# Taking the first and last LayerNorm of a tile with tokens on the partitions, in a four-layer decoder trunk on eight cores

### What is the reference?

```python
mod = silu(c) @ w_c + b_c                      # per sequence, not per token
shift, scale, gate = split(mod, 3)
h = layer_norm(x) * (1 + scale) + shift        # the "first" norm of a layer
u = h @ w_in                                   # 1024 -> 8192
...                                            # conv + RG-LRU branch, short-conv branch
merged = sigmoid(g_a) * o_a + sigmoid(g_b) * o_b
res = ALPHA * x + gate * (merged @ w_o)
x_new = layer_norm(res) * ln_g + ln_b          # the "last" norm of a layer
```

### What does the change do?

The first norm of a tile (layer 0) is computed on rows as they come from memory: tokens on partitions, bn_stats and bn_aggr on VectorE, one ScalarE pass that normalizes, transposes on TensorE, and an eviction that applies scale and shift and writes HN (H and HE in the plan, in halves of 256 tokens). Tile 0 is staged in the unused half of X. The raw x that the residual needs is loaded and transposed later (X). The sample tokens keep the old path. The last norm of tiles 2 and 3 is taken the other way round (E): X is transposed into PSUM, statistics are taken there, and normalize, gain and bias are applied on rows that go straight to the output. The plan's order changes with it, also of the modulation units M.

```diff
@@ -307,6 +307,7 @@
     class Ring:
         def __init__(self, name, n, w, dt=F32):
             t = sb(name, [128, n * w], dt)
+            self.t = t
             self.ap = [t[:, i * w:(i + 1) * w] for i in range(n)]
             self.b = [Buf(f"{name}{i}") for i in range(n)]
             self.n = n
@@ -344,6 +345,10 @@
         lt["io"] = 1 - k
         return k, LT[:, k * 1024:(k + 1) * 1024], LTB[2 * k:2 * k + 2]
 
+    STA = sb("STA", [128, 4, 12])
+    MV = sb("MV", [128, 4, 2])
+    RS = sb("RS", [128, 4, 2])
+    STB = [Buf(f"ST{i}") for i in range(2)]
     LNR = sb("LNR", [128, 4, 512])
     LNRB = [Buf(f"LNR{i}") for i in range(4)]
     F32R = mybir.dt.float32r
@@ -369,56 +374,60 @@
         return r
 
 
-    plan = [("IN",), ("X", 0)]
-    plan += [("M", 0, u) for u in range(8)]
-    plan += [("LN0", 0)]
+    def spread(base, extra):
+        out = []
+        for i, x in enumerate(base):
+            out += x
+            out += extra.get(i, [])
+        return out
+
+    plan = [("IN",), ("H", 0, 0), ("H", 0, 1)]
+    plan += [("M", 0, u) for u in (0, 4, 1, 5, 2, 6, 3, 7)]
+    plan += [("HE", 0, 0), ("HE", 0, 1)]
     for (ta, tb) in ((0, 1), (2, 3)):
         for l in range(DEPTH):
-            first = l == 0 and ta == 0
-
-            if ta == 2 and l == 0:
-                late = [("LN", 1, DEPTH - 1), ("Y", 1), ("X", 3), ("LN0", 3)]
-            elif first:
-                late = []
+            last = l == DEPTH - 1
+
+            ex1 = {}
+            if ta == 0 and l == 0:
+                ex1 = {0: [("H", 1, 0)], 2: [("HE", 1, 0), ("XS",), ("H", 1, 1)],
+                       4: [("HE", 1, 1), ("LN0",)], 5: [("M", 0, 8), ("M", 0, 9)],
+                       6: [("X", 1), ("M", 0, 10), ("M", 0, 11)]}
+            elif l == 0:
+                plan += [("LN", 1, DEPTH - 1)]
+                ex1 = {0: [("H", 3, 0)], 3: [("HE", 3, 0), ("H", 3, 1)], 5: [("HE", 3, 1)], 6: [("Y", 1)]}
             else:
-                late = [("LN", tb, l - 1)]
-            s1 = [[("A", ta, l, c)] for c in range(NCH)]
-            if first:
-                for u in range(8, 12):
-                    s1[u - 8].append(("M", 0, u))
-                s1[2].append(("X", 1))
-                s1[4].append(("LN0", 1))
+                plan += [("LN", tb, l - 1)]
+            if ta == 0:
+                ex1[6] = ex1.get(6, []) + [("SL", l)]
+            if ta == 2 and l > 0:
+                ex1[4] = [("PO", l - 1)]
+            plan += [("G", l)] + spread([[("A", ta, l, c)] for c in range(NCH)], ex1)
+
+            ex2 = {}
             if ta == 0 and l < DEPTH - 1:
                 for i in range(6):
-                    s1[1 + i].append(("M", l + 1, i))
+                    ex2[i] = [("M", l + 1, 2 * i), ("M", l + 1, 2 * i + 1)]
+            if l == 0:
+                ex2[5] = ex2.get(5, []) + [("X", ta)]
+                if ta == 2:
+                    ex2[2] = [("X", 3)]
+            plan += spread([[("A", tb, l, j), ("BA", ta, l, j), ("BB", ta, l, j)] for j in range(NCH)], ex2)
+            plan += [("P3", ta, l, jj) for jj in range(4)]
+
+            ex3 = {}
+            if not last:
+                plan += [("LN", ta, l)]
+            elif ta == 0:
+                plan += [("LN", 0, l)]
+                ex3 = {0: [("H", 2, 0)], 1: [("HE", 2, 0), ("H", 2, 1)], 3: [("HE", 2, 1)], 5: [("Y", 0)]}
+            else:
+                ex3 = {0: [("E", 2, 0)], 2: [("E", 2, 1)], 4: [("PO", l)]}
             if ta == 0:
-                s1[6].append(("SL", l))
-            if ta == 2 and l > 0:
-                s1[4].append(("PO", l - 1))
-            plan += [("G", l)] + late
-            for x in s1:
-                plan += x
-
-            s2 = [[("A", tb, l, c)] for c in range(NCH)]
-            if ta == 0 and l < DEPTH - 1:
-                for i in range(6):
-                    s2[1 + i].append(("M", l + 1, 6 + i))
-            for j in range(NCH):
-                plan += s2[j]
-                plan += [("BA", ta, l, j), ("BB", ta, l, j)]
-            plan += [("P3", ta, l, jj) for jj in range(4)]
-
-            plan += [("LN", ta, l)]
-            if l == DEPTH - 1:
-                plan += [("Y", ta)]
-                if ta == 0:
-                    plan += [("X", 2), ("LN0", 2)]
-            for j in range(NCH):
-                plan += [("BA", tb, l, j), ("BB", tb, l, j)]
-                if j == 4 and ta == 0:
-                    plan += [("SO", l)]
+                ex3[4] = [("SO", l)]
+            plan += spread([[("BA", tb, l, j), ("BB", tb, l, j)] for j in range(NCH)], ex3)
             plan += [("P3", tb, l, jj) for jj in range(4)]
-    plan += [("LN", 3, DEPTH - 1), ("Y", 3), ("PO", DEPTH - 1)]
+    plan += [("E", 3, 0), ("E", 3, 1)]
 
     def units_of(at):
         k = at[0]
@@ -539,14 +548,128 @@
             view = pst[:, h * 512:(h + 1) * 512].rearrange("p (c r) -> p c r", r=128)[:, :, 0:nrows]
             cp("act" if h else "dve", dst(4 * h), view, [bb[h]], dstb(4 * h))
 
+    def load_rows(src, r, o, n):
+        pst, bb = rows_T(src, r)
+        evict_T(pst, bb, r, lambda c: X[:, c:c + 4, o:o + r], lambda c: [XB[cc][n] for cc in range(c, c + 4)])
+
     def load_x(t):
-        for (n, c0, W, kind) in parts(t):
-            nb, src, r = (4, xp_d, 128) if kind == "p" else (1, xs_d, 64)
-            for tb in range(nb):
-                r0 = t * 512 + tb * 128 if kind == "p" else 0
-                pst, bb = rows_T(src[r0:r0 + r, :], r)
-                o = c0 + tb * 128
-                evict_T(pst, bb, r, lambda c: X[:, c:c + 4, o:o + r], lambda c: [XB[cc][n] for cc in range(c, c + 4)])
+        for tb in range(4):
+            r0 = t * 512 + tb * 128
+            load_rows(xp_d[r0:r0 + 128, :], 128, (t % 2) * 512 + tb * 128, t % 2)
+
+    def load_xs():
+        load_rows(xs_d[:, :], 64, 1024, 2)
+
+    def flat(sl):
+        return sl.rearrange("p a b -> p (a b)")
+
+    def stats(srcs, h, i, srcB):
+        k = 2 * h + i
+        for q in range(2):
+            P.add("dve", lambda e, q=q: e.bn_stats(out=STA[:, k, 6 * q:6 * q + 6], in_=srcs[q]), [srcB[q]], [STB[h]],
+                  cost=0.6, lat=0.16)
+        P.add("dve", lambda e: e.bn_aggr(out=MV[:, k, :], in_=STA[:, k, :]), [STB[h]], [STB[h]], cost=0.12, lat=0.16)
+
+    def rstd(h, eps):
+        k = 2 * h
+        act(RS[:, k:k + 2, 0:1], MV[:, k:k + 2, 1:2], AF.Sqrt, [STB[h]], [STB[h]], bias=float(eps))
+        P.add("dve", lambda e: e.reciprocal(out=RS[:, k:k + 2, 0:1], in_=RS[:, k:k + 2, 0:1]), [STB[h]], [STB[h]],
+              cost=0.12, lat=0.16)
+        stt(RS[:, k:k + 2, 1:2], MV[:, k:k + 2, 0:1], -1.0, RS[:, k:k + 2, 0:1], ALU.mult, ALU.mult, [STB[h]],
+            [STB[h]])
+
+    hs = {}
+
+    def entry(t, h):
+        slots = []
+        for tb in (2 * h, 2 * h + 1):
+            if t == 0:
+                sl = X[:, 2 * tb:2 * tb + 2, 512:1024]
+                sB = [XB[2 * tb][1], XB[2 * tb + 1][1]]
+                key = f"st{tb}"
+            else:
+                k, io, sB = next_io()
+                sl = io.rearrange("p (a b) -> p a b", b=512)
+                key = f"io{k}"
+            src = xp_d[t * 512 + tb * 128:t * 512 + tb * 128 + 128, :].rearrange("r (a b) -> r a b", b=512)
+            P.add("sp", lambda e, sl=sl, src=src: e.dma_start(out=sl, in_=src), writes=sB, dma=key, cost=0.5, lat=2.2,
+                  xfer=1.6)
+            slots.append((sl, sB))
+            i = tb % 2
+            stats([sl[:, q, :] for q in range(2)], h, i, sB)
+        rstd(h, LN_EPS)
+        for i in range(2):
+            sl, sB = slots[i]
+            act(sl, sl, AF.Identity, sB + [STB[h]], sB, bias=RS[:, 2 * h + i, 1:2], scale=RS[:, 2 * h + i, 0:1])
+        hs[t, h] = slots
+
+    def entry_evict(t, h, two):
+        n = t % 2
+        for q in range(2):
+            pr = next_pair()
+            for cc in range(4):
+                c = 4 * q + cc
+                bk = 2 * pr + cc // 2
+                o = (cc % 2) * 256
+                for i in range(2):
+                    sl, sB = two[i]
+                    transpose(bank(bk)[:, o + i * 128:o + i * 128 + 128], sl[:, c // 4, (c % 4) * 128:(c % 4) * 128 + 128],
+                              IDN[:, :], reads=[sB[c // 4], IDNB], writes=[BANKB[bk]])
+            for cc in range(4):
+                c = 4 * q + cc
+                bk = 2 * pr + cc // 2
+                o = (cc % 2) * 256
+                hn = HN[:, c, n * 512 + h * 256:n * 512 + h * 256 + 256]
+                src = bank(bk)[:, o:o + 256]
+                rd = [BANKB[bk], modb(0, c), modb(0, 8 + c)]
+                if cc < 2:
+                    act(hn, src, AF.Identity, rd, [HNB[c][n]], bias=MOD[:, 0, c, 0:1], scale=MOD[:, 0, 8 + c, 0:1])
+                else:
+                    ew("dve", lambda e, hn=hn, src=src, c=c: e.tensor_scalar(
+                        out=hn, in0=src, scalar1=MOD[:, 0, 8 + c, 0:1], scalar2=MOD[:, 0, c, 0:1], op0=ALU.mult,
```

(54 more changed lines are left out.)

### What does the profiler show before the change?

One profiled execution on the slowest core, in us unless ns is written; L12 is line 12 of the kernel. 1 busy time (PEld: TensorE's weight loads), 2 busy tenths in 40 slices (PEclk: granted clock), 3 DMA queues, 4 the chain that ended last, 5 costly groups with the idle time before them and its releaser, 6 DMA issues.

```text
span 3169.2 us, 56255 instructions; the slowest of 8 cores (3149.3 to 3169.2 us)
## 1 busy us (share of the span) xinstructions
PE 2869.1 (91%) x15902; PEld 1400.0 (44%) x16192; DVE 2118.7 (67%) x3581; ACT 1995.4 (63%) x3293; POOL 1350.7 (43%) x2174
## 2 busy tenths in 40 slices
PE   4889998999989999889886989999999999998987
PEld 2444444444544445444444434443444444443443
DVE  3686657766578765877745766678666866686654
ACT  3677637775477764777534766567664865486642
POOL 2455414554245641454411554336432554255421
PEclk9999998999999999999998999999999999999998
DMA  8969958799588994768755778877887788767873
GB/s 165 172 110 158 148 95 148 128 162 152 89 149 133 155 156 86 135 119 141 124 117 129 126 133 146 138 124 130 148 149 120 127 144 151 138 115 119 150 134 77
DMA packets 115697, 423.08 MB, mean 133 GB/s; under 512 B 12889, under 2 KB 13017, under 8 KB 115394
## 3 DMA queue, kind: packets, MB, share of 16 engines
q0 software_dynamic: 109440, 398.51, 75.2%
q1 hardware_dynamic: 5954, 20.95, 1.9%
HBM read 807.54 MB, written 10.32 MB: 258 GB/s over the span
## 4 chain that ended last, share of the span: by engine, by line
PE 74%; DVE 8%; issue 7%; ACT 6%; DMA 3%; POOL 2%; DVEq 0%; ACTq 0%; POOLq 0%; SPq 0%
PE PS L513 68%; PE PS L653 2%; DVE X L492 2%; PE PS L656 2%; DMA LT<-xp 2%; DVE PXA L499 1%; ACT L477 1%; PE PS L520 1%; DMA yp<-LT 1%; DMA WB<-wmain 1%; POOL PTI L492 1%; ACT X L477 1%; ACT PXA L477 1%; DVE PTR L780 1%; DVE LT L492 0%
## 5 line engine op out<-in xcount | busy, mean ns | idle before, releaser
L513 PE MATMUL PS<-HN,WB 128*128 128x512 bf16 (+1 forms) x10036 | 1931.7, 345 | 114.2 <-ACT PTAB L477 14.0
L513 PEld LDWEIGHTS PS<-HN,WB 128*128 128x128 bf16 x10240 | 858.8, 99 | 1092.5 <-issue 194.8
L443 POOL DMA_DIRECT2D WB<-wmain x704 | 397.4, 565 | 1151.9 <-PE PS L513 722.7
L499 DVE SCALAR_TENSOR_TENSOR PXA<-PAX,PRM,PXA 128x512 f32<-128x512 f32 x384 | 334.4, 875 | 92.5 <-ACT PXA L477 79.6
L477 ACT ACT_TABLE_LOAD x267 | 342.6, 1283 | 72.9 <-PE PS L513 50.5
L499 DVE SCALAR_TENSOR_TENSOR PTAB<-PTAB,PS 128x512 f32<-128x512 f32 x256 | 173.7, 683 | 238.3 <-PE PS L513 198.9
L477 ACT ACTIVATE LNR<-X 128x512 fp32r<-128x512 f32 (+1 forms) x320 | 168.5, 548 | 217.4 <-PE PS L656 165.0
L477 ACT ACTIVATE PTAB<-PS 128x512 f32<-128x512 f32 x256 | 150.9, 594 | 222.5 <-PE PS L513 210.2
L513 PE MATMUL PS<-YB,WB 128*128 128x512 bf16 (+1 forms) x1264 | 254.7, 343 | 8.3 <-DVE STAB L499 5.3
L513 PE MATMUL PS<-YA,WB 128*128 128x512 bf16 (+1 forms) x1254 | 253.3, 342 | 4.9 <-issue 2.4
L513 PE MATMUL PS<-MG,WB 128*128 128x512 bf16 (+1 forms) x1257 | 237.5, 346 | 20.5 <-DVE MG L492 13.4
(11 more groups left out here) (122 smaller groups left out, 3601.2 us busy)
## 6 DMA issues: line engine op xcount, KB each, us to landing
WB<-wmain POOLq DMA_DIRECT2D x704, 512.0 KB, 7.3
WB<-wc POOLq DMA_DIRECT2D x48, 512.0 KB, 10.0
LT<-xp SPq DMA_DIRECT2D x16, 512.0 KB, 4.9
yp<-LT SPq DMA_DIRECT2D x16, 512.0 KB
WG<-wmain POOLq DMA_DIRECT2D x8, 512.0 KB, 11.9
LT<-sst SPq DMA_DIRECT2D x4, 384.0 KB, 6.4
sso<-LT SPq DMA_DIRECT2D x4, 384.0 KB
LT<-prm SPq DMA_DIRECT2D x1, 256.0 KB, 8.7
```

What stands on the lines that cost most here:

```text
L443: P.add("pool", lambda e, dst=WB[slot], srcd=seq[j]: e.dma_start(out=dst[:, :], in_=srcd), writes=[WBB[slot]], dma=f"wb{slot}", cost=0.6, ...
L499: return ew("dve", lambda e: e.scalar_tensor_tensor(out=out, in0=in0, scalar=scalar, in1=in1, op0=op0, op1=op1), out, [in0, in1], reads, w ...
L513: ins = e.matmul(out, l_, r_, start=(i == 0), stop=(i == n - 1))
```

### How long did it take before?

| what | us or share |
|---|---|
| time of the kernel, median of 3 | 3173.61 (3169.98 to 3397.39) |
| time of the profiled execution | 3170.77 |
| span of its slowest core | 3169.2 (cores: 3149.3 to 3169.2) |
| TensorE busy | 2869.1 (91%) |
| VectorE, ScalarE, GpSimd busy | 2118.7 (67%), 1995.4 (63%), 1350.7 (43%) |
| share of the chain that ended last in matmuls of L513 | 68% |
| weight loads (queue 0) | 398.51 MB, 75.2% of 16 transfer engines |
| loads and stores of rows (queue 1) | 20.95 MB, 1.9% |
| first input projection starts | 63.76 |
| granted TensorE clock of the core, mean | 0.967 |

### Faster or slower?

Change in run time: -0.67%.

The changed kernel takes 0.9933 of the time of the kernel before (95% interval 0.9911 to 0.9955): faster by 0.7%. Its profiled execution took 3148.93 us against 3170.77, its slowest core 3147.2 against 3169.2. Every ratio here compares only executions in which no die ran at a lower clock, and of a profile in which one did only the other die is read.

The account below looks back on a forecast made before the run. The prediction took TensorE to bound nearly the whole kernel, the change acting where it idles. Savings of 6 (start net of reload) + 14 (middle) + 3 (modulation units) + 7 (last norm of tile 2) + 8 (tail) = 38 us gave 3136 us, range 3095 to 3168.

Parts of the forecast that it names:

- the middle: First norms of tiles 1 to 3: 12 us more TensorE work against 12 idle us at the switch and 14 of stalls; net 14 saved.
- the last norm of tile 2: End of the kernel: this norm, spread among projections, gives 7 us.
- the start: Before the first projection: tile 0's x skips two staging buffers, statistics on ones go; projection near 46 us, not 63: 18 saved.
- the modulation units: Middle of the kernel: moving them to the stage with fewer weights per microsecond may give 3 us.
- the tail: Behind the last projection: transposes, statistics, four chained GpSimd adds and a store take near 26 us instead of 34, 8 saved.
- The price of the raw reload: Tile 0's later raw load: 32 more transposes, 4 x 1.94 us, and some 4 us for loads; leaves the start net 6.

### Why was the prediction right, and which of its steps failed?

The time forecast was 3136 us, in a range of 3095 to 3168, most likely within 2%. The kernel became 0.7% faster, about 22 us of the 38 expected, so direction and range held. The size was in part luck. Of the forecast's five terms, those for the tile switch with the other norms in the middle and for the last norm of tile 2 had the right mechanism; the terms for the start and the modulation units had the wrong sign; the tail gained for a reason that the forecast did not name. The misses partly cancelled.

**The main cause.** The gain is work moved out of two blocks in which TensorE had stood idle. Layer 3 of the first pass, which holds the switch of tiles, went from 423.9 to 399.1 us; with the old entry of tile 2 put back in one block it took 424.1. In that block, TensorE waited 9.0 us for the last norm of tile 0, whose result its store transposes, and 10.1 us for the rows of tile 2 (core 1; 14.1 and 9.1 in the kernel before), and none while the first norm of tile 2 ran, busy 33.0 of 33.0 us. With store and load spread among the projections and the first norm of tile 2 left out, layer 3 took 399.5 us. So it is the place of store and load that shortened the switch, and not the new axis of the norm: TensorE did not wait for the old one. A kernel with the whole old norm spread was not measured. The stretch with the last norm of tile 2 went from 93.2 to 79.1 us. Against these 39 us stand 21 lost in layer 1, by the new place of the modulation units (the matmuls on weights that give shift, scale and gate of the next layer): put back alone they brought layer 1 from 419.6 to 396.7 us, and moved alone in the kernel before they made it slower (ratio 1.0177, 1.0082 to 1.0272).

Over the whole span TensorE idles as long as before (275 against 274 us, median core); what fell is its busy time, from 2881 to 2859 us, at 32 matmuls more. The mean granted clock of those cores rose from 0.970 to 0.978, which as an estimate is 0.8% of the busy time, some 24 us. So the idle time taken out of the two blocks, about 31 us, came back elsewhere, 13.5 of it in layer 1, and what stayed is by this estimate mostly the clock.

**The start (forecast 18 us less; measured 1.1 more).** The step that failed was that the first projection would come near 46 us once x did not wait for two staging buffers. It came at 63.7, against 62.6 before, and x landed later than before. The chain of the changed kernel shows what it waited for:

```profile
4.85 0.79 SPq L595
5.69 42.04 DMA X<-xp
47.82 0.71 DVE STA L569
```

Rows of x issued by 5.7 us landed at 47.7. In the kernel before, with two buffers, the last rows of the tile were on TensorE at 39.7:

```profile
39.68 1.94 PE L520 MATMUL PS<-IDN,LT 128*128 128x128 f32 x8 [3.23 <-DMA LT<-xp]
```

The transfers of the changed kernel up to 60 us, issue by issue (count, KB each, median us to landing):

```profile
DMA packets 3673, 11.06 MB, mean 184 GB/s; under 512 B 352, under 2 KB 480, under 8 KB 3671
...
WB<-wc POOLq DMA_DIRECT2D x8, 512.0 KB, 21.4
WB<-wmain POOLq DMA_DIRECT2D x7, 512.0 KB, 9.8
X<-xp SPq DMA_DIRECT2D x4, 512.0 KB, 32.5
LT<-xp SPq DMA_DIRECT2D x2, 512.0 KB, 42.6
WG<-wmain POOLq DMA_DIRECT2D x1, 512.0 KB, 36.6
```

Taking x out of the ring of buffers let all of it be asked for at once, beside eight units of modulation weights, the gate weights, and half of tile 1 as well. All share one rate, 184 GB/s with the transfers busy 0.98 of the time: the loads of x took 32 and 43 us, where a load of x through the two buffers took 10 us (9.7 with the old start put back alone). The forecast had counted twelve weight units and the four loads of x but not the two of tile 1. The Trainium skill says in its page "DMA: Bandwidth & Descriptors", section "Issuing engines are not separate DMA queues", that transfers started from different engines run on the same 16 DMA engines and interleave; the landings here (x issued by SyncE 32.5 us, weights issued by GpSimd 21.4) agree. Whether the delay comes from the four loads at once or from the two of tile 1 stays open.

The forecast also had nothing between the landing and the first projection. It took 15.6 us, from 47.7 to 63.3: until 51.9 for statistics and normalization, then with TensorE alternating between transposes and modulation units, 8.0 of 11.3 us busy. With the old start put back alone, the last rows were on TensorE at 38.6 us and the first projection began at 61.8 (core 1), 23 us later. So the new norm did shorten the work behind the rows, by some 8 us, and the later landing took that back. The new norm with its rows still loaded through two buffers was not tried.

**The price of the raw reload (forecast 12 us, 7.8 for transposes and 4 for transfers).** With the old start and no reload, the last matmul on w_o of tile 0 in layer 0 ended 6.9 us earlier and that of tile 1 5.6: right in kind, half in size. With nothing gained at the start, the new entry of tile 0 is a net loss of about 6 us in layer 0. The whole was also 5.6 us shorter (median core), but by layers that differed by up to 17 us and cancelled, so that agreement is luck.

**The middle (forecast 14 us net).** This term held the first norms of tiles 1 to 3: 12 us more TensorE work, 12 us of idle time ended at the switch, 14 us of stalls ended at the two other norms. Layer 3 alone gave 24.8. The step was mis-sized: it took 12 us of idle time, where on core 1 TensorE idled 30.5 of the 142.1 us of the switch and then 6.9 of 111.0, and it left out that the granted clock was lower there (0.86, then 0.98), which goes with 7.5 us less busy time. The part of tile 3 fits too: layer 0 of the second pass became 9.5 us shorter. That of tile 1 does not show: layer 0 of the first pass, with the start's reload in it, became 3.5 us longer. Layers 1 and 2 of the second pass, without a changed norm, lost 10.5 us again (345.3 to 352.6, 345.5 to 348.7); why stays open. They are longer than before in every other kernel measured, also where only the modulation units were moved (353.1 and 353.8).

**The modulation units (forecast 3 us gained).** This is the step with the wrong sign. The forecast compared the weights per microsecond of the two stages and moved the units to the stage with fewer. But the twelve units then stand in the first three quarters of one stage. In layer 1 the transfers worked 0.77 of the time in a first stretch, with two of the units (0.88 before, with five), and 1.03 in a later one, with eight (0.95 before, with four); the eight weight buffers hold too little to load ahead across a stage. TensorE then waited 10.9 us for weights in that layer. A second wait of 6.6 us, for the first norm's result (HN) of the sample tokens, comes with the same move; both appear too where only the modulation units were moved (6.8 and 6.8 us). In sum TensorE idled 13.5 us more in layer 1 and was busy 7.3 us longer. Over layers 1 and 2 together the new place cost 24.1 us in the changed kernel and 27.6 where it was the only change. How this falls on the two layers hangs on what else the kernel holds: with the old start and the new place layer 1 took 410.1 us and layer 2 412.6, against 419.6 and 395.6. How the loss divides between weights and the order that the list scheduler chose around them stays open, as does why the second pass of the kernels with units put back and with units moved alone is 8.5 and some 16 us longer.

**The last norm of tile 2 (forecast 7 us, measured 14).** Right in kind, half in size. With the block put back, this stretch took 93.8 us instead of 79.1; the ratios of the two whole kernels (0.9957 and 0.9933) do not stand clear of each other. On core 1 TensorE idles 5.4 us less in the stretch (6.0 instead of 11.4) and is busy 7.5 us less. Of the busy time, sixteen matmuls on ones of 0.23 us are 3.7 us, a saving that the forecast left out here; the rest was not separated, and the granted clock went from 0.94 to 0.96. Whether spreading the old norm would have given the same was not tried.

**The tail (forecast 8 us, measured 2.9).** The tail, from the last matmul on w_o to the end, went from 32.2 to 29.3 us on the median core, but with the old last norm put back it was 29.3 us too. So the new norm gave the tail nothing. What that kernel still has of the change is the store of the last state moved ahead, and the 2.9 us go with it. In the old tail that store came last:

```profile
3166.41 0.68 DVE L505 COPY LT<-PS 6x512 f32<-6x512 f32 x1 [1.95 <-DMA yp<-LT]
3167.22 0.29 SPq L565 DMA_DIRECT2D psto<-LT  x1
```

The new tail, in order of time (start us, us, engine, line):

```profile
3122.36 2.49 DVE L569 BATCH_NORM_STATS2 STA<-PS 128x6 f32<-128x512 f32 x4
...
3125.03 1.28 ACT L486 ACT_TABLE_LOAD   x1 [25.10 <-DVE MV L571]
...
3128.59 1.23 DVE L501 TENSOR_TENSOR PXA<-PXA,PTZ 128x1024 f32<-128x1024 f32 x1 [1.40 <-ACT PXA L486]
...
3129.73 1.22 DVE L501 TENSOR_TENSOR PTR<-PTR,PTZ 128x1024 f32<-128x1024 f32 x1
3129.96 3.19 POOL L501 TENSOR_TENSOR PXA<-PXA,PBX 128x1024 f32<-128x1024 f32 x1 [40.56 <-DVE PXA L501]
...
3130.86 3.37 DVE L501 TENSOR_TENSOR PTI<-PTI,PTZ 128x1024 f32<-128x1024 f32 x1
3133.12 3.31 POOL L501 TENSOR_TENSOR PTR<-PTR,PBX 128x1024 f32<-128x1024 f32 x1
...
3139.67 2.33 POOL L501 TENSOR_TENSOR PA<-PA,PBX 128x1024 f32<-128x1024 f32 x1
...
3142.07 0.33 SPq L670 DMA_DIRECT2D yp<-PA  x1
```

The forecast was 26 us in place of 34. Its 34 us began ahead of the last 2 us of w_o, and its 26 became 28.9 on this core. It named the right chain, four additions on GpSimd, but priced each at 2.64 us. The first three took 3.2 to 3.3, all four 12.1 instead of 10.6. Behind them the last store took 5.1 us to the end of the span instead of about 3. Before them stand 11.8 us, for which the forecast gave no terms: transposes, statistics in two halves, a table load and the reciprocal root that wait for both halves, and the first passes of ScalarE and VectorE.

### What carries over to other kernels?

When a transformation and a new place for the work come together, test them apart: here the gain at the switch came from a store and a load moved among matmuls, while the new axis gave nothing in the tail, and at the start only what the later landing of the rows took back. Count the instructions of every variant in its trace: one here had lost a whole norm, as a later line overwrote its entry in the plan. Before a load is freed from its buffers, add up everything that will then be asked for at once: here the transfers were already full, and the last rows landed 8 to 10 us later than through two buffers. A gain in one stretch is not yet a gain of the whole; layers without any change differed here by up to 17 us from kernel to kernel. Side work that streams weights is spread as evenly as the buffers are deep, by transfer share per stretch rather than by the mean of a stage.

### What did the runs show of the hardware that was not expected?

In the tail, a VectorE multiply of two SBUF operands of 128x1024 took 1.23 us before GpSimd had begun and 3.37 and 3.35 us where it began while GpSimd was adding, while GpSimd's own additions took 3.19 to 3.31 us against 2.33 for the last, which no multiply overlapped. The multiply that began at 3130.86 ended at 3134.23, 1.1 us behind the end of the addition at 3133.15, which is about its own length again. It also goes the other way: the multiply that began at 3129.73, before GpSimd's first addition at 3129.96, took 1.22 us, and the addition ended 2.2 us behind that multiply's end at 3130.95. The Trainium skill, page "SBUF — State Buffer", section "SBUF: two separate sides", calls the port pair of VectorE and GpSimd an exclusive lock on which the loser fully blocks; both multiplies agree with it.
